# Hybrid decoder layer with 32 experts: who gives ring slots back, the form of the expert bias, and the place of tile 0's router

## What was changed

VectorE's count `vector_used` now gives the vector chunks back: SyncE waits for it directly, and TensorE's `slots_back` is gone. The `GT2` chunks stand ahead of the `GL` and `GA` chunks in `PLAN`, and SyncE waits for all 16 vector parts before its first expert load. The expert bias stays float32 on 64 partitions in `z_lru` (two halves under each other) and is added by products on row tiles of 32; its splitting on ScalarE and VectorE is gone. `sh2_bc` moves to `z_lru` and is spread once `merged` is complete; the second load of `x` is issued earlier. The turn and the router of tile 0 leave the last step of the output projection and stand behind it, with 14 filler products in place of 32, and the rank product stands behind the router of tile 1. The three early `vector_row` calls move behind the V projection.

```diff
-        "LY0 LY1 LY2 GATES1 LY3 GL0 GL1 GL2 GL3 GT20 GA0 GT21 GA1 GT22 GA2 GT23 GA3 WO0 WO1 WO2 WO3").split()
+        "LY0 LY1 LY2 GATES1 LY3 GT20 GT21 GT22 GT23 GL0 GL1 GL2 GL3 GA0 GA1 GA2 GA3 WO0 WO1 WO2 WO3").split()
+def used(n):
+    return n + 1 - sum(v <= n for v in VECTOR_CHUNKS)
...
+        sh2_bc = z_lru[:, 0:1024]
-        sh2_bc = z_q[:, 1024:2048]
...
-        b_e1 = z_gate[0:3 * EXPERTS, 0:2048]
-        b_e1_parts = [z[0:3 * EXPERTS, 1024:1536].bitcast(BF16) for z in (z_t, z_c)]
+        b_e1 = z_lru[0:2 * EXPERTS, 1024:2048]
...
-        bias_pick = z_t[0:3 * EXPERTS, 256:256 + BLOCK // 2].bitcast(BF16)
+        bias_pick = z_t[0:2 * EXPERTS, 256:256 + BLOCK]
...
             def load(n, dst, src):
-                if n >= RING:
-                    sp.wait_ge(chunk_used, n - RING + 1)
+                if n - RING in VECTOR_CHUNKS:
+                    sp.wait_ge(vector_used, VECTOR_CHUNKS.index(n - RING) + 1)
+                elif n >= RING:
+                    sp.wait_ge(chunk_used, used(n - RING))
...
+            sp.wait_ge(vector_used, len(VECTOR_CHUNKS))
             all_experts(sp, experts)
...
-                    if i == 1 and k == KT - 1:
-                        back = slots_back(n)
...
                 if i == 1:
-                    mm.then_inc(chunk_used, back)
+                    mm.then_inc(chunk_used, 1)
...
-                if PROJ[j] == KC:
-                    vector_row(G1)
-                    vector_row(SH2)
-                    vector_row(SC2)
+            vector_row(G1)
+            vector_row(SH2)
+            vector_row(SC2)
...
             for k in range(KT):
                 w_out_step(3, k)
-                if k == 2:
-                    turn_h2(0, 0)
-                    turn_h2(0, 1)
-                if k == 5:
-                    route(0, 0)
-                    route(0, 1)
+            turn_h2(0, 0)
+            turn_h2(0, 1)
...
-            keep_clock(14)
+            keep_clock(4)
+            route(0, 0)
+            route(0, 1)
             pe.wait_ge(x1_done, 3)
...
-            keep_clock(14)
+            keep_clock(6)
             turn_h2(1, 0)
             turn_h2(1, 1)
+            keep_clock(4)
+            route(1, 0)
+            route(1, 1)
             pe.wait_ge(hit_done, 1)
             pe.matmul(ps[:, 6, 2 * EXPERTS:3 * EXPERTS], before[:, :], hit_b[:, 0, :], start=True, stop=True).then_inc(rank_ps, 1)
-            route(1, 0)
-            route(1, 1)
             keep_clock(4)
...
-                            pe.matmul(ps[64 * c:64 * (c + 1), 4 + b, :], bias_pick[:, :],
-                                      b_e1_parts[b][:, 512 * c:512 * (c + 1)], start=True, stop=False,
-                                      tile_position=(0, 64 * c))
+                            own = slice(EXPERTS * b, EXPERTS * (b + 1))
+                            pe.matmul(ps[64 * c:64 * (c + 1), 4 + b, :], bias_pick[own, :],
+                                      b_e1[own, 512 * c:512 * (c + 1)], start=True, stop=False,
+                                      tile_position=(EXPERTS * b, 64 * c))
...
             for c in range(5):
+                vector_parts((1, 1, 1, 1, 1)[c])
                 rope_cos(c)
-                vector_parts((2, 2, 2, 1, 0)[c])
+                vector_parts((1, 1, 0, 0, 0)[c])
                 rope_sum(c)
...
             bias_part(1, 2)
-            bias_rest(0, 1)
             gate_attn(2)
             gate_attn(3)
-            bias_rest(1, 2)
             vector_part(GT2, 3)
+            bias_part(2, 3)
             gate_attn(4)
             gate_attn(5)
-            bias_rest(2, 2)
-            bias_part(2, 3)
             bias_part(2, 4)
...
-            b1_part(0, slice(0, 3 * EXPERTS))
-            act.wait_ge(rows_out_1, 16 * 4)
             spread(G1, g1_bc, g1_spread)
             spread(SC2, gsc_bc, gsc_spread)
-            read_gate(10)
-            read_gate(11)
-            b1_part(1, slice(EXPERTS, 2 * EXPERTS))
-            read_gate(12)
-            read_gate(13)
-            b1_part(2, slice(2 * EXPERTS, 3 * EXPERTS))
-            b1_part(3, slice(2 * EXPERTS, 3 * EXPERTS))
+            for n in range(10, 2 * KT):
+                read_gate(n)
+            act.activation(stats[:, 12:13], eps[:, 0:1], ACT.Sqrt)
+            act.wait_ge(merged, KT)
+            spread(SH2, sh2_bc, sh2_spread)
+            for b in range(2):
+                load(b_e1[EXPERTS * b:EXPERTS * (b + 1), :], a["b_e1"][0, :, b * D:(b + 1) * D], b1_loaded)
...
             y_square(1, 0)
+            y_square(1, 1)
+            y_root(1)
             h2_t_out(0, 0)
             h2_t_out(0, 1)
-            y_square(1, 1)
-            y_root(1)
```

More of the change, by code:

```diff
@@ L73 @@
 VECTOR_CHUNKS = [n for v in ADA_B for n in v]
+def used(n):
+    return n + 1 - sum(v <= n for v in VECTOR_CHUNKS)
+MIXER_USED = used(MIXER_CHUNKS - 1)
 E1_CHUNKS, E2_CHUNKS = KT, KT // 2
@@ L128, in layer @@
         zeros = sb("zeros", [33, P], BF16)
-        expert_hot = sb("expert_hot", [3 * EXPERTS, EXPERTS + 1])
+        expert_hot = sb("expert_hot", [2 * EXPERTS, EXPERTS + 1])
         eps = sb("eps", [P, 1])
@@ L250, in layer @@
         bada_loaded, rows_out_1, rows_out_2 = sem("bada_loaded"), sem("rows_out_1"), sem("rows_out_2")
-        bias_split, b1_cast, b1_sub = sem("bias_split"), sem("b1_cast"), sem("b1_sub")
+        bias_split = sem("bias_split")
         y_ps, zero_set = sem("y_ps"), sem("zero_set")
@@ L345, in experts @@
                         n = MIXER_CHUNKS + r * EXPERT_CHUNKS + m
-                        sp.wait_ge(chunk_used, turn * (UNROLL * EXPERT_CHUNKS) + (n - RING + 2))
+                        sp.wait_ge(chunk_used, turn * (UNROLL * EXPERT_CHUNKS) + (n - MIXER_CHUNKS + MIXER_USED - RING + 2))
                         unit = ring[:, n % RING:n % RING + 2, :].rearrange("p i n -> p (i n)")
@@ L404, in proj_bank_free @@
                     pe.wait_ge(proj_read, j - 1)
[L406 to L413, removed]
             def project_tile(j, i):
@@ L650, in _ @@
             mm.then_inc(route_t_ps, 1)
-            pe.wait_ge(b1_cast, 4)
+            pe.wait_ge(b1_loaded, 16 * 2)
             def experts(turn, q, p):
@@ L731, in _ @@
             dve.wait_ge(pool_set, 4)
-            for q in range(3):
+            for q in range(2):
                 own = slice(EXPERTS * q, EXPERTS * (q + 1))
@@ L890, in _ @@
             ins.then_inc(k_rep_done, 1)
-            dve.wait_ge(chunk_used, VC + 1)
+            dve.wait_ge(chunk_used, used(VC))
             dve.tensor_tensor(v_sb[:, :, :], ps[:, 1, :].rearrange("p (t n) -> p t n", t=TT),
                               b_v[:, None, :].broadcast_to([P, TT, PROJ_W]), ALU.add).then_inc(v_done, 1)
+            dve.wait_ge(bada_loaded, 16 * 4)
+            dve.wait_ge(late_loaded, 16 * 12)
+            vector_row(G1, bada_early[:, 0, :])
+            vector_row(SH2, bada_early[:, 1, :])
+            vector_row(SC2, bada_early[:, 2, :])
             def lru_squares(b):
@@ L1037, in bias_part @@
                 dve.wait_ge(bias_split, count)
[L1040 to L1047, removed]
             dve.wait_ge(b_out_loaded, 16 * 3)
@@ L1135, in pick_bias @@
             def pick_bias(e):
-                return dve.tensor_scalar(bias_pick[:, :], ones_b[0:3 * EXPERTS, 0:BLOCK], expert_hot[:, e], None, ALU.mult)
+                return dve.tensor_scalar(bias_pick[:, :], ones[0:2 * EXPERTS, 0:BLOCK], expert_hot[:, e], None, ALU.mult)
             def rank_tile(t):
@@ L1205, in experts @@
                         dve.wait_ge(rank_done, p + 2)
-                    dve.wait_ge(chunk_used, turn * (UNROLL * EXPERT_CHUNKS) + (MIXER_CHUNKS + r * EXPERT_CHUNKS + 1))
+                    dve.wait_ge(chunk_used, turn * (UNROLL * EXPERT_CHUNKS) + (MIXER_USED + r * EXPERT_CHUNKS + 1))
                     for t in range(TT):
@@ L1212, in experts @@
                     pick_tokens(bass.ds(e + 1, 1))
-                    dve.wait_ge(chunk_used, turn * (UNROLL * EXPERT_CHUNKS) + MIXER_CHUNKS + r * EXPERT_CHUNKS + E1_CHUNKS)
+                    dve.wait_ge(chunk_used, turn * (UNROLL * EXPERT_CHUNKS) + MIXER_USED + r * EXPERT_CHUNKS + E1_CHUNKS)
                     dve.tensor_scalar(g_c, ps[:, 4, :], LIMIT, None, ALU.min).then_inc(g_done, 1)
@@ L1225, in experts @@
                     hsel_out(done + 2)
-                    dve.wait_ge(chunk_used, turn * (UNROLL * EXPERT_CHUNKS) + MIXER_CHUNKS + (r + 1) * EXPERT_CHUNKS)
+                    dve.wait_ge(chunk_used, turn * (UNROLL * EXPERT_CHUNKS) + MIXER_USED + (r + 1) * EXPERT_CHUNKS)
                     dve.tensor_copy(o_sb, ps[:, 6, :]).then_inc(o_done, 1)
@@ L1313, in _ @@
             for c in range(4):
-                act.wait_ge(chunk_used, LX[c] + 1)
+                act.wait_ge(chunk_used, used(LX[c]))
                 for i in range(2):
@@ L1320, in _ @@
             for c in range(5):
-                act.wait_ge(chunk_used, (QC[c] if c < 4 else KC) + 1)
```

(31 more changed lines are left out.)

## What the kernel has to compute

```python
# D=1024, SEQ=256, 16 query heads and 4 key/value heads of 64, 32 experts, top 4, float32
mod = silu(c) @ w_ada + b_ada                  # six vectors of 1024: sh1 sc1 gt1 sh2 sc2 gt2
h = rms_norm(x, g_pre_mix) * (1 + sc1) + sh1
q, k, v, lx, ly, ga, gl = split(h @ w_in + b_in)
attn = banded_sink_attention(rope(q), rope(k), v, sinks)
lru = rg_lru(causal_depthwise_conv(lx), ...) * gelu(ly)
y = (sigmoid(ga) * attn + sigmoid(gl) * lru) @ w_out + b_out
x = x + gt1 * rms_norm(y, g_post_mix)
h = rms_norm(x, g_pre_ffn) * (1 + sc2) + sh2
logits = h @ w_router + b_router               # top 4 of 32, softmax over the four
for e in experts:                              # for the tokens that chose e
    g, u = split(h[tokens] @ w_e1[e] + b_e1[e])
    g = minimum(g, 7); u = clip(u, -7, 7)
    y2[tokens] += weight * ((g * sigmoid(1.702 * g) * (u + 1)) @ w_e2[e] + b_e2[e])
x = x + gt2 * rms_norm(y2, g_post_ffn)
```

## Where the time went without the edit

| what | value |
|---|---|
| median of 3 runs | 1215.35 us (1211.24 to 1215.99) |
| profiled execution | 1209.77 us, span 1208.1 us |
| TensorE (PE) busy | 1099.7 us, 91% |
| VectorE (DVE) busy | 349.1 us, 29% |
| ScalarE (ACT) busy | 191.6 us, 16% |
| DMA | 463.21 MB, mean 383 GB/s |
| expert products, line 670 | 459.7 us in 2048 products |
| expert products, line 697 | 226.8 us in 1024 products |

### Profiler output for the unedited kernel

One profiled execution on the slowest core, in us unless ns is written; L12 is line 12 of the kernel. 1 busy time (PEld: TensorE's weight loads), 2 busy tenths in 40 slices (PEclk: granted clock), 3 DMA queues, 4 the chain that ended last, 5 costly groups with the idle time before them and its releaser, 6 DMA issues.

```text
span 1208.1 us, 13661 instructions
## 1 busy us (share of the span) xinstructions
PE 1099.7 (91%) x5273; PEld 512.7 (42%) x5273; DVE 349.1 (29%) x806; ACT 191.6 (16%) x406; POOL 21.3 (2%) x35
## 2 busy tenths in 40 slices
PE   3999899899999999999999999999999999989996
PEld 1777788554444444333333333333333333333332
DVE  0875667643122112121111111111121111111113
ACT  2235673331001001100100010001000100010002
POOL 1012000000000000000000000000000000000000
PEclk9999999999999999999999999999999999999999
DMA  9999926735999999999999999999999999999994
GB/s 350 381 375 348 338 85 211 276 140 233 426 430 426 429 429 427 429 429 429 428 428 429 428 429 428 430 427 429 429 427 430 429 429 429 427 429 430 427 428 179
DMA packets 62993, 463.21 MB, mean 383 GB/s; under 512 B 5787, under 2 KB 30803, under 8 KB 37270
## 3 DMA queue, kind: packets, MB, share of 16 engines
q1 hardware_dynamic: 59296, 456.16, 91.4%
q10 hardware_dynamic: 3669, 6.69, 1.7%
HBM read 461.77 MB, written 1.06 MB: 383 GB/s over the span
## 4 chain that ended last, share of the span: by engine, by line
PE 53%; DMA 37%; DVE 6%; ACT 2%; issue 1%; SPq 0%; ACTq 0%; DVEq 0%
DMA ring<-in_w_e 35%; PE ps L670 20%; PE ps L697 12%; PE ps L431 7%; PE ps L641 3%; PE ps L603 3%; PE ps L542 2%; DMA ring<-in_w_ada 2%; DVE z_gate L846 1%; PE ps L634 1%; PE ps L686 1%; PE ps L659 1%; PE ps L682 1%; PE ps L429 1%; ACT z_p L1366 1%
## 5 line engine op out<-in xcount | busy, mean ns | idle before, releaser
L670 PE MATMUL ps<-ring,z_attn 128*64 128x512 f32 x2048 | 459.7, 596 | 59.5 <-DMA ring<-in_w_e 59.4
L670 PEld LDWEIGHTS ps<-ring,z_attn 128*64 128x64 f32 x2048 | 152.6, 136 | 347.8 <-issue 223.0
L697 PE MATMUL ps<-ring,z_q 128*64 128x512 f32 x1024 | 226.8, 594 | 2.6
L431 PE MATMUL ps<-z_h,ring 128*128 128x256 f32 x672 | 149.8, 383 | 4.6 <-DVE z_gate L846 3.4
L1215 DVE TENSOR_SCALAR z_attn<-ps 128x512 f32<-128x512 f32 x32 | 22.1, 692 | 419.8 <-PE ps L670 419.8
L1563 ACT ACTIVATE z_attn<-z_attn 128x512 f32<-128x512 f32 x32 | 20.2, 631 | 758.0 <-DVE z_attn L1215 758.0
L431 PEld LDWEIGHTS ps<-z_h,ring 128*128 128x128 f32 x672 | 127.8, 192 | 24.4 <-issue 5.9
L697 PEld LDWEIGHTS ps<-ring,z_q 128*64 128x64 f32 x1024 | 84.6, 137 | 122.8 <-issue 114.9
L1227 DVE COPY z_q<-ps 128x512 f32<-128x512 f32 x32 | 22.1, 691 | 207.3 <-PE ps L697 207.3
L641 PE MATMUL ps<-z_q 64*128 64x512 f32 x264 | 65.6, 615 | 0.8 <-DVE z_q L1227 0.8
L603 PE MATMUL ps<-z_h,z_t 128*64 128x512 f32 x264 | 63.6, 600 | 0.7 <-DVE z_t L1133 0.7
(11 more groups left out here) (243 smaller groups left out, 648.6 us busy)
## 6 DMA issues: line engine op xcount, KB each, us to landing
ring<-in_w_e SPq DMA_DIRECT2D x192, 2048.0 KB, 33.0
ring<-in_w_ada SPq DMA_DIRECT2D x24, 1024.0 KB, 13.8
ring<-in_w_in SPq DMA_DIRECT2D x22, 1024.0 KB, 12.2
ring<-in_w_out SPq DMA_DIRECT2D x4, 1024.0 KB, 6.6
z_attn<-in_x ACTq DMA_DIRECT2D x1, 1024.0 KB, 4.9
z_q<-rows_kept ACTq DMA_DIRECT2D x2, 512.0 KB, 9.1
z_gate<-in_x ACTq DMA_DIRECT2D x1, 1024.0 KB, 11.1
out<-z_lru ACTq DMA_DIRECT2D x2, 512.0 KB, 2.6
```

The source lines that it names most:

```text
L431: mm = pe.matmul(dst, w[:, k, i * P:(i + 1) * P], h_t[:, k, :], start=(k == 0), stop=(k == KT - 1))
L670: mm = pe.matmul(ps[64 * c:64 * (c + 1), 4 + b, :], hsel[:, k % 4, k // 4, :], w[:, b * D + 512 * c:b * D + 512 * (c + 1)], start=False, s ...
L697: mm = pe.matmul(ps[64 * c:64 * (c + 1), 6, :], act_t[:, k % 4, k // 4, :], w[:, (k % 2) * D + 512 * c:(k % 2) * D + 512 * (c + 1)], start ...
```

## A guess before measuring

The prediction took the kernel, where the change acts, as bound by TensorE and behind it by the transfers. Gains of 2.5, 2.3, 2.7 and 0.5 us sum to 8.0 us, for a forecast of 1207.5 us, range 1203 to 1214.

## On the chip

Change in run time: -1.2%.

The kernel after takes 1198.65 us (median of 4 runs, 1198.57 to 1200.59) against 1213.77 us for the kernel before (4 runs): ratio 0.988, interval 0.9855 to 0.9905. The two profiled executions are 1198.59 and 1209.77 us, 11.2 us apart. The forecast was 1207.5 us, range 1203 to 1214. On another chip, beside the last two experiments, the same pair took 1202.71 and 1210.89 us, ratio 0.9925 (0.9904 to 0.9947). How one kernel can differ by 4 us is part of the story. Counted in the code and in the traces, the kernel after issues 18 filler products (4, 6, 4 and 4) ahead of the loop and the kernel before 32 (14, 14 and 4); the 14 named with the change leave out the last four.

The account below looks back on a forecast made before the run.

Parts of the forecast that it names:

- the forecast's frame: From the change to the loop's end: the end moves by as much as the first expert product moves.
- its sum for that product: At the first expert product: four gains ahead of it together bring it 8.0 us earlier.
- early wait for VectorE, up to the last vector row: Early projections: TensorE's 3.4 us wait for VectorE's vector parts goes; 2.5 us counted, projections still lean on rotary steps.
- wait ahead of the output projection: Ahead of the output projection: without splitting the expert bias, about 1.2 us of 3.5 us stay, gaining 2.3 us.
- turn and router of tile 0 out of the output projection: Output projection: 1.04 and 1.87 us of work move into time fillers occupied; tile 1 comes about 2.7 us earlier.
- behind it, to the first expert product: Behind the output projection: tile 1's router no longer follows the rank product, tile 0's rank and pick follow it; 0.5 us.
- The bias products in the loop: Expert loop: what the float32 bias products cost or save TensorE should not show.
- Expert loads that wait for VectorE's last vector parts: First expert loads: held back, but their 12 chunks need some 30 us and should be in long before the first expert.
- strongest counter-case: Turns, routers, gathers: fewer fillers, earlier and longer low clock, early gain swallowed by softmax; 1218 us; slower had chance 0.07.

Follow-up runs that it names:

- the last two experiments: The kernel after unchanged, 1202.71 us; and the kernel after with tile 0's turn and router back in the output projection and 36 fillers, 1201.08 us.

## Looking back

### Why the prediction missed, and where it held

The time fell because TensorE reached its first expert product 11.9 us earlier (269.42 us instead of 281.35 us), and the loop of experts behind it kept its length (927.5 us against 926.8 us from that product to the end). That was the forecast's frame, and it held. The time of 1198.65 us lies below the forecast's range of 1203 to 1214 us. The step that failed is its sum for that product, 8.0 us: it made the waits of TensorE too short, and it had no term for the clock that falls behind them. The traces put the 11.9 us together as follows, with the forecast's terms beside them:

| term | forecast | traces |
|---|---|---|
| early wait for VectorE, up to the last vector row | 2.5 us | 4.1 us, of which a fall of the clock took 1.7 us back: 2.4 us |
| wait ahead of the output projection | 2.3 us | 3.2 us, and 1.7 us of clock behind it |
| turn and router of tile 0 out of the output projection | 2.7 us | 2.7 us |
| behind it, to the first expert product | 0.5 us | 2.0 us |

The last two rows belong together, since tile 0's work only moved from one stage to the next: of their 4.7 us the experiments give about 1.3 us to its move and 3.4 us to the rank product's place and the fillers.

**The end follows the first expert's products.** The float32 bias is in all kernels of this table but the two with "bias as before". Times are us from the start of each span.

| trace | first expert product | its 64 products done | TensorE's last group | end |
|---|---|---|---|---|
| kernel before (bias as before) | 281.35 | 295.13 | 1196.89 | 1208.1 |
| before, gap filled with fillers (bias as before) | 281.53 | 295.31 | 1196.75 | 1207.9 |
| before, float32 bias alone | 277.12 | 290.90 | 1192.55 | 1204.8 |
| after, early wait put back | 272.84 | 288.39 | 1190.04 | 1202.3 |
| after, tile 0 and rank product put back | 275.06 | 291.41 | 1193.13 | 1205.3 |
| after, tile 0 alone put back | 269.22 | 283.00 | 1184.40 | 1196.6 |
| kernel after, first trace | 269.42 | 283.20 | 1184.68 | 1196.9 |
| kernel after, second trace | 267.79 | 283.12 | 1184.59 | 1196.8 |

From the end of the first 64 products to TensorE's last group all eight traces take 901.4 to 901.8 us, at 429 GB/s for most of it. From the start of those products they take 915.2 to 918.1 us, since three traces have them at a low clock (15.5 to 16.5 us instead of 13.95 us). So the frame held, with the end of these products as the better mark than their start: with the early wait put back the first product came 3.4 us later and the end 5.4 us later.

**The bias products in the loop cost nothing.** They kept TensorE busy for 34.8 us instead of 26.5 us, and its waits for expert weights fell from 59.4 us to 40.8 us. The stretch of 901.4 to 901.8 us above is the same with either bias. Behind it the six traces with the float32 bias take 12.2 us to the end and the other two 11.2 us, because the last store landed after 3.6 or 3.7 us instead of 2.6 us; why is not known. So a lead of 12.2 us at TensorE's last group became 11.2 us at the end. The Trainium skill, "TensorE: Matmul & The Clock Gate", section "The mechanism" of its Part 3, says that products at different tile positions overlap in the array. The trace agrees: eight product records of about 0.61 us each fit into 1.09 us.

**Expert loads that wait for VectorE's last vector parts.** The first of them was issued at 214.1 us instead of 175.9 us, and the slots were refilled at 395 GB/s while the output projection ran. No cost, as forecast.

**The early wait was undercounted.** The forecast took 2.5 us of the 3.4 us in which TensorE waited for VectorE's vector parts, since it expected the rotary steps and the softmax behind them to hold TensorE back. The traces have 4.1 us of lead at the gate products. With a wait of 3.5 us put back into the kernel after, they began 3.5 us later, and so did the gate products of the second half, behind the softmax of the first heads. Nothing up to there held TensorE back; the wait was worth its whole length. The other 0.6 us of lead were not separated. In the first trace of the kernel after, the clock then fell at 140 us and took 1.7 us back.

**The wait ahead of the output projection was undercounted, because it cost clock too.** The forecast gave 2.3 us. The wait fell from 3.53 us to 0.36 us, 3.2 us, and the work behind it got faster by another 1.7 us: in the kernel before the head took 1.84 us for products that take 1.04 us, and the first 54 steps 24.27 us instead of 23.34 us. With fillers in this gap and nothing else changed both ran at full clock (1.04 and 23.34 us). That execution, and the one with the float32 bias alone, had a fall of the clock near 143 us already; but the kernel after with the early wait put back, and the second trace of the kernel after, had no earlier fall and a gap of 0.36 us here, and their heads took 1.04 us as well. So the standstill brought the clock down there. The Trainium skill, "TensorE: Matmul & The Clock Gate", section "HAM oscillation — how this bites in real kernels", describes that a wait between groups of products lets the clock fall, so that the next group starts cold; these rows agree. Over many runs little of this reached the median: the float32 bias alone took 1210.2 us against 1211.36 us. The profiled execution of that kernel had its first expert product 4.2 us earlier, and most other runs had a lower clock than it.

**Turn and router of tile 0 behind the output projection: counted at 2.7 us, worth about 1.3 us.** The forecast had them fill time that filler products occupied. They left the projection, but not for nothing: behind it they pushed the turn of tile 1 from 5.3 us to 6.2 us after the projection's end, and rank and pick came later. With both left inside the projection and only the rank product moved, the way from the head of the projection to the first expert product took 47.0 us instead of 45.7 us, and the kernel 1201.08 us against 1202.71 us for the full change on the same chip: in the medians nothing of the 1.3 us is left.

**The rank product behind the router of tile 1: counted at 0.5 us, worth about 3.4 us in the traces.** In the kernel before, TensorE stood still for 2.04 us ahead of the rank product and then ran the router in 3.60 us at half the clock; from the end of the projection to the first expert product it took 19.4 us. With only this product moved, tile 0's work left in the projection and four fillers added, that stage took 16.0 us. With the rank product in its old place it took 20.8 us, the clock between 260 and 275 us was 0.61 instead of 1.00, and the kernel took 1206.79 us (10 runs) against 1201.08 us (4 runs, another chip). By their ratios to the kernel before, 0.9948 and 0.9912, that is 4.4 us, with intervals that touch. The edit joins the order and the fillers; which of the two keeps the clock up was not separated.

**The clock was booked as a risk only.** The strongest counter-case was that fewer fillers would make the clock fall earlier, for 1218 us. In part it came true: the change runs 18 fillers instead of 32, and in all three traces with 18 of them the clock falls between 254 and 264 us, behind tile 0's turn and router, where the traces with 32 or more hold 1.00 until the gap at the rank product, if they have one. But such a fall is short (0.62 and 0.53 for 4 us in the first trace of the kernel after; in the other two the clock fell once more ahead of the first expert's products), and the falls behind the two gaps of the kernel before are gone. The range made no room for a gain in clock.

**The size of the measured gain is partly luck.** At a clock of 0.993 and above the kernel after takes 1198.5 to 1198.7 us, at 0.987 to 0.988 it takes 1202.6 to 1202.9 us. The kernel before goes from 1208.6 us at 0.992 to 1216.5 us at 0.984. The first comparison (1198.65 against 1213.77 us, 15.1 us) met the kernel after on its good side and the kernel before on its bad one, since 27 further runs of it have a median of 1211.36 us. The second (1202.71 against 1210.89 us, 8.2 us) met the kernel after mostly on the other side; the two traces, with clocks of 0.994 and 0.992, give 11.2 us. Taken from the 1215.35 us that the forecast started at, 11.2 us would have ended at 1204.2 us, inside its range of 1203 to 1214 us.

What stays open: why the clock falls at the gate products near 140 us in some executions and not in others (3.64 us in the first execution of the kernel after, 1.97 us in the second, and 1.96 us in the kernel before), and where it is low in the runs that left no trace.

### What to carry to other kernels

When a loop bound by transfers starts behind a stage bound by one engine, count what moves the loop's first product, and count waits of that engine in full. Give each standstill of TensorE a second term for the clock behind it: here a gap of 3.5 us cost 1.7 us more, and in the traces taking a gap of 2 us away, by order and four fillers, was worth more (3.4 us) than moving 2.7 us of work (1.3 us). Real work placed in a gap is not a filler for free when the next tile's work is due there. And look at the clock of every run before trusting a difference of 4 us.

### What was not expected of the hardware

One kernel, unchanged, took 1198.51 and 1202.9 us on the same chip with mean clocks of 0.993 and 0.987: a difference of 0.4% that went with the clock. A gap of 2.4 us ahead of the gate products near 140 us brought the clock down in five of the eight traces and not in the other three, so the same program can lose 1.7 us there or not; in the execution with fillers ahead of the output projection it did, at 144.8 us, long before the fillers, where eight products took 3.50 us instead of 1.96 us. And in both traces of the unchanged kernel after the end was the same within 0.1 us, though their clocks fell in different places.
